# Sparse attention: the softmax weights scaled in place and turned by transposes

## The diff under test

In the sparse attention no diagonals are made. ScalarE multiplies head 0's weights of a unit by the inverse in place, VectorE those of head 1, and TensorE turns both by transposes against the identity. `weights_ready` is the old `diag_ready`. The latent attention keeps its diagonals and its matmuls.

```diff
@@ turn
-        pe.wait_ge(self.diag_ready, 2 * (n + 1))
+        pe.wait_ge(self.weights_ready, 2 * (n + 1))
         for a in range(2):
             at_least(pe, self.pt_ready, 2 * (n - 1) + a + 1)
             for s in range(self.units[n][1] + 1):
-                mm = pe.matmul(self.pr[a][:, s * P:(s + 1) * P], self.p[:, slot, a, s * P:(s + 1) * P], self.diag[:, slot, a, :],
-                               start=True, stop=True)
+                out, weights = self.pr[a][:, s * P:(s + 1) * P], self.p[:, slot, a, s * P:(s + 1) * P]
+                if self.pool_diagonals:
+                    mm = pe.matmul(out, weights, self.diag[:, slot, a, :], start=True, stop=True)
+                else:
+                    mm = pe.transpose(out, weights, self.ident)
             mm.then_inc(self.turned, 1)
@@ vector, after the inverse of unit n-1
             dve.reciprocal(self.inverse[:, slot, :], self.total[:, slot, :]).then_inc(self.inverted, 1)
+            if not self.pool_diagonals:
+                weights = self.p[:, slot, 1, 0:self.width(n - 1)]
+                dve.wait_ge(self.inverted, n)
+                dve.tensor_scalar(weights, weights, self.inverse[:, slot, 1:2], None, ALU.mult).then_inc(self.weights_ready, 1)
@@ scalar, after the exponentials of unit n
             act.wait_ge(self.inverted, n)
-            for a in range(2):
-                act.activation(self.diag[:, slot, a, :], self.ident, ACT.Copy, scale=self.inverse[:, slot, a:a + 1])\
-                    .then_inc(self.diag_ready, 1)
+            weights = self.p[:, slot, 0, 0:self.width(n - 1)]
+            act.activation(weights, weights, ACT.Copy, scale=self.inverse[:, slot, 0:1]).then_inc(self.weights_ready, 1)
```

More of the change, by code:

```diff
@@ L1634 @@
 class StickBreaking:
-    names = ["z_done", "neg_ready", "exp_done", "log_ready", "high_ready", "rest_ready", "soft_ready", "diag_ready", "sum_done",
+    names = ["z_done", "neg_ready", "exp_done", "log_ready", "high_ready", "rest_ready", "soft_ready", "weights_ready", "sum_done",
              "w_ready", "w_masked", "o_done", "o_taken", "copied_consts"]
@@ L1658, in signals @@
         (self.z_done, self.neg_ready, self.exp_done, self.log_ready, self.high_ready, self.rest_ready, self.soft_ready,
-         self.diag_ready, self.sum_done, self.w_ready, self.w_masked, self.o_done, self.o_taken, self.copied_consts) = sems
+         self.weights_ready, self.sum_done, self.w_ready, self.w_masked, self.o_done, self.o_taken, self.copied_consts) = sems
     def at(self, slot):
@@ L1693, in sums @@
         hh, s = self.step(n)
-        pe.wait_ge(self.diag_ready, n + 1)
+        pe.wait_ge(self.weights_ready, n + 1)
         if n == 0:
@@ L1769, in gpsimd @@
                 pool.tensor_tensor(diagonal, diagonal.bitcast(F32), repeat(self.const["before"], 1, 2), ALU.mult)\
-                    .then_inc(self.diag_ready, 1)
+                    .then_inc(self.weights_ready, 1)
             if n:
@@ L2594 @@
 class PairAttention:
-    names = ["scored", "dve_step", "added_ready", "max_ready", "exp_ready", "sum_inverted", "diag_ready", "turned", "pt_ready",
+    names = ["scored", "dve_step", "added_ready", "max_ready", "exp_ready", "sum_inverted", "weights_ready", "turned", "pt_ready",
              "o_done", "o_taken"]
@@ L2617, in signals @@
     def signals(self, *sems):
-        (self.scored, self.dve_step, self.added_ready, self.max_ready, self.exp_ready, self.inverted, self.diag_ready,
+        (self.scored, self.dve_step, self.added_ready, self.max_ready, self.exp_ready, self.inverted, self.weights_ready,
          self.turned, self.pt_ready, self.o_done, self.o_taken) = sems
```

## The computation

```python
score = where(admissible, score, -inf)            # indexer
top_val, top_idx = lax.top_k(score, topk)         # topk = 128 keys per query
kg, vg = gather(k, top_idx), gather(v, top_idx)
logits = einsum('bqhd,bqkhd->bhqk', qb, kg) * HEAD_DIM ** -0.5 + bias
logits = where(valid, logits, -inf)
p = jax.nn.softmax(logits, axis=-1)
return einsum('bhqk,bqkhd->bqhd', p, vg)
```

## Baseline

| | |
|---|---|
| median of 3 runs | 3479.16 us (3472.32 to 3482.79) |
| profiled execution, its span | 3471.81 us, 3470.0 us |
| busy over the span: PE, PEld, DVE, ACT, POOL | 95%, 81%, 67%, 46%, 14% |
| turning in this stage (L2630), 160 matmul records | 23.4 us |
| diagonals on ScalarE (L2698), 32 | 10.9 us, 388 ns each |
| exponentials (L2692), 128 / 256 / 384 / 512 wide | 394 / 500 / 608 / 714 ns each |
| shift on VectorE (L2668), 16 | 7.2 us, 449 ns each |
| GpSimd's additions (L3546), 2 heads x 128 / 256 / 384 / 512 | about 0.73 / 1.28 / 1.81 / 2.35 us each |

### Profiler output for the unedited kernel

The page is one execution under the profiler, slowest core; times in us unless marked ns, Lnnn a source line. Parts: engine busy times, 40 slices in busy tenths (PEclk is TensorE's granted clock), DMA queues, the critical chain, the costliest instruction groups (busy, mean ns, idle before and its releaser), DMA issues. The chain is left out here.

```text
span 3470.0 us, 59568 instructions
## 1 busy us (share of the span) xinstructions
PE 3295.9 (95%) x24514; PEld 2820.8 (81%) x24514; DVE 2335.0 (67%) x3196; ACT 1581.1 (46%) x2553; POOL 482.7 (14%) x399
## 2 busy tenths in 40 slices
PE   8999999899999999999998899998999989989998
PEld 8998676778998799986767699986999756669986
DVE  7877476448885588764845488755886258758852
ACT  5552435236552355524352365525655253645541
POOL 0003113540003000031135300030000100300001
PEclk9999999999999999999999899999999999999999
DMA  4236220012235232452200122442333222122331
GB/s 160 98 130 193 77 67 32 4 50 92 103 131 168 79 110 99 140 176 74 67 27 4 51 104 103 145 153 76 133 110 108 75 76 72 44 78 90 106 112 59
DMA packets 81590, 327.38 MB, mean 94 GB/s; under 512 B 11905, under 2 KB 11905, under 8 KB 65833
## 3 DMA queue, kind: packets, MB, share of 16 engines
q1 hardware_dynamic: 81320, 323.57, 27.4%
HBM read 321.15 MB, written 4.74 MB: 94 GB/s over the span
## 5 line engine op out<-in xcount | busy, mean ns | idle before, releaser
L236 DVE TENSOR_TENSOR w_low<-w_raw,w_high 128x1024 fp32r<-128x1024 f32 (+1 forms) x241 | 340.6, 1413 | 466.3 <-ACT w_high L228 465.3
L228 ACT ACTIVATE w_high<-w_raw 128x1024 fp32r<-128x1024 f32 (+1 forms) x241 | 284.9, 1183 | 551.6 <-PE ffa_ps L254 169.5
L834 DVE TENSOR_TENSOR w_low<-w_raw,w_high 128x1024 fp32r<-128x1024 f32 (+1 forms) x186 | 220.7, 1187 | 20.2 <-ACT w_high L713 10.6
L713 ACT ACTIVATE w_high<-w_raw 128x1024 fp32r<-128x1024 f32 (+1 forms) x186 | 190.2, 1023 | 3.0 <-PE ffa_ps L254 1.6
L252 PE MATMUL mix_proj_ps<-mix_x_high,w_high 128*128 128x512 f32 x416 | 169.8, 408 | 13.6 <-DVE mix_x_low L401 13.5
L253 PE MATMUL mix_proj_ps<-mix_x_low,w_high 128*128 128x512 f32 x416 | 166.2, 400 | 0.0
L254 PE MATMUL mix_proj_ps<-mix_x_high,w_low 128*128 128x512 f32 x416 | 166.0, 399 | 0.0
L252 PE MATMUL ffa_ps<-ffa_hid_high,w_high 128*128 128x512 f32 x352 | 140.9, 400 | 0.6 <-DVE w_low L236 0.6
L252 PE MATMUL b_f_ps<-b_f_hid_high,w_high 128*128 128x512 f32 x352 | 139.5, 396 | 0.5 <-DVE w_low L236 0.5
L254 PE MATMUL b_f_ps<-b_f_hid_high,w_low 128*128 128x512 f32 x352 | 139.2, 395 | 0.0
L253 PE MATMUL b_f_ps<-b_f_hid_low,w_high 128*128 128x512 f32 x352 | 139.2, 395 | 0.0
(11 more groups left out here) (748 smaller groups left out, 10939.9 us busy)
## 6 DMA issues: line engine op xcount, KB each, us to landing
ffa_quarters<-in_ffa_seven SPq DMA_DIRECT2D x40, 1024.0 KB, 4.8
ffb_quarters<-in_ffb_seven SPq DMA_DIRECT2D x40, 1024.0 KB, 4.8
b_f_quarters<-in_ffn_seven SPq DMA_DIRECT2D x40, 1024.0 KB, 4.9
w_raw<-in_mix_in SPq DMA_DIRECT2D x77, 512.0 KB, 3.4
w_raw<-in_ffa_out SPq DMA_DIRECT2D x32, 704.0 KB, 5.4
w_raw<-in_ffb_out SPq DMA_DIRECT2D x32, 704.0 KB, 5.2
w_raw<-in_ffn_out SPq DMA_DIRECT2D x32, 704.0 KB, 4.1
ffa_ada_raw<-in_w_ada SPq DMA_DIRECT2D x80, 256.0 KB, 3.0
```

Source lines behind the costliest of these rows:

```text
L228: act.activation(self.high[:, self.place(n, 0, kt)], self.raw[:, n % SLOTS, :kt * P], ACT.Copy).then_inc(self.rounded, 1)
L236: dve.tensor_tensor(self.low[:, whole], self.raw[:, n % SLOTS, :kt * P], self.high[:, whole].bitcast(F32), ALU.subtract).then_inc(self.spl ...
L713: act.activation(ops.split(group, r)[0], ops.source(group, r), ACT.Copy).then_inc(part_rounded, 1)
L834: dve.tensor_tensor(low, ops.source(group, r), high.bitcast(F32), ALU.subtract).then_inc(part_split, 1)
```

## Measured

The kernel needs nearly the same time, 0.27% more.

The changed kernel takes 3485.57 us (median of 22 runs, 3477.25 to 3490.31) against 3476.87 us for 22 runs of the kernel before: ratio 1.0027, 95% interval 1.002 to 1.0033. That is 8.7 us slower. The profiled execution has a span of 3476.7 us.

What follows compares the result with a forecast made beforehand. TensorE bounds the sparse attention's middle before the change; afterwards VectorE, waiting for GpSimd, sets the pace. +10 us up to the last unit and about 3 us back in the tail sum to +7 us: 3,486 us, range 3,473 to 3,496.

Steps and rivals of the forecast that it cites:

- The wait: Sparse attention, second block: most scalings of the first 13 units wait 0.7 to 2 us for GpSimd's addition.
- VectorE sets the pace: Up to the last unit: some 16 us more, less about 6 us of VectorE's idle time, is +10 us.
- The tail gives some back: After the last unit, with GpSimd done: halved turns give back about 3 us.
- The turning: TensorE's turning of weights in sparse attention: halved, by about 1.0 us per 512-wide unit, 2.6 us for four units.
- the bad case: Every scaling waits a whole GpSimd addition and thinned-out TensorE loses its full clock: 3,495 us.
- The gain that did not come: If the scaling slipped in ahead of GpSimd, the stage gains only some 5 us: 3,474 us.

## Looking back

### Why the prediction was right

**The cause.** The kernel became 0.27% slower (interval 0.20% to 0.33%) because the new VectorE scaling of head 1 waits for GpSimd, whose next addition the shift just before the scaling releases. With the scaling in the form of tensor_scalar that also writes the row's sum, which does not wait, in the same place, the kernel took 0.9999 of the time before (0.9989 to 1.001). In the changed kernel the 16 scalings took 22.5 us; once GpSimd had finished, one took 0.35, 0.42 and 0.49 us for 256, 384 and 512 elements, and a 128-wide tensor_scalar took 0.29 us free of GpSimd, both with the scaling put ahead of the shift and with head 1's diagonal made by VectorE, so 4 x 1.55 = 6.2 us of work and some 16 us of wait.

**The wait was read from the profile before.** The prediction saw that a tiny VectorE tensor_scalar, the shift, took 0.17 us beside an idle GpSimd and 1.17 us inside one of its instructions (the prediction calls it an addition; it is the multiplication by the gate), and inferred the same for the new scaling. This held: thirteen scalings waited, the number that was forecast, by 0.5 to 2.1 us each where 0.7 to 2 had been forecast. The Trainium skill, page "SBUF — State Buffer", section "Who interferes with whom", states that GpSimd and VectorE share a pair of ports, held by whichever begins first for its whole instruction; that tensor_scalar can take them, and any VectorE operation with two SBUF inputs against a GpSimd instruction that reads SBUF; but not the tensor_scalar that also writes its accumulator. No trace shows the ports; the durations agree: 2.42 us for the plain scaling of 128 elements, 2.48 us as tensor_tensor with both operands in SBUF, 0.35 us with the accumulator.

**VectorE sets the pace: right, in size too.** The prediction had some +10 us up to the last unit: 16 us more on VectorE, less 6 us of idle time. In the two profiled executions the time from the first add to the last unit's shift grew from 43.6 to 52.7 us, +9.1 us; four units in the middle took 13.92 us instead of 10.99. Both terms were a little small. The prediction counted 1 us of wait for each of the thirteen, low in its own range; it was 16.3 / 13 = 1.25 us. On the trace, 22.5 us of scalings, 0.9 of it behind the last shift, less 3.6 us that the shifts are shorter, is 18.0 us; and all 7.4 us for which VectorE had waited on TensorE went into it. That sum is 10.6 us, 1.5 more than measured; some 1.0 of this is that the record of the next add begins 0.07 to 0.08 us before that of the scaling ends, 14 times.

**The tail gives some back: right, a little less.** Forecast 3 us; the time from the last shift to the next stage's first ScalarE work fell from 13.60 to 11.39 us, 2.2 us. The turning itself is halved at full clock, 2.05 to 1.09 us for a 512-wide unit; over the whole stage, at the lower clock, it fell from 23.4 to 15.5 us.

**The clock was left out of the sum.** It stood only in the bad case. TensorE's granted clock did fall, to 0.69 and 0.81 in the middle of the stage where it had been 1.00 (a mixture of the two levels, 1.2 and 2.4 GHz), with TensorE idle between units where it had been busy throughout. Inside the stage this probably cost little: VectorE was full at either clock, for 10.65 and 10.69 us of 11 here, and for 10.69 us of 11 at 0.97 and 1.00 with the scaling written as a tensor_tensor, where the kernel was as slow (3485.4 us against 3475.17). Behind the stage, the next one's first eight matmuls took 5.4 us at a clock of 0.71 instead of 3.7 us at 1.00, and ScalarE waited 1.7 us longer for them. The sum is then +9.1 - 2.2 + 1.7 = +8.6 us. The forecast was 10 - 3 = +7 us; the same two terms measured 9.1 - 2.2 = +6.9 us. What brought the clock down stays open. It was not the transposes alone: with the same transposes and no wait it stood at 0.94 and 1.00 (with the scaling ahead of the shift at 0.74 and 0.95). Nor was it TensorE's idle time alone: with the tensor_tensor TensorE was busy for only 7.33 and 7.01 us of 11.

**How much of the agreement is luck.** The forecast of 3,486 us and the measured 3485.57 us lie closer together than the reasoning deserves. The prediction added its 7 us to 3479.16 us, the median of three runs; over 22 runs the kernel before takes 3476.87 us, 2.3 us less, and the change cost 8.7 us, 1.7 more than forecast. The two errors nearly cancel. The traces' +8.6 us beside the medians' 8.7 us are no proof to a microsecond either: they come from one execution of each kernel, and with head 1's diagonal made by VectorE the stage was 7.4 us longer in its one trace, where the medians differ by 5.4 us.

**The gain that did not come.** The prediction said that without the wait the stage would gain only some 5 us, as GpSimd needs nearly all the time itself. With the scaling free of waits the profiled stage was 3.1 us shorter than before (54.1 us from the first add to the next stage, against 57.2), and with head 1's scaling left out 3.3 us. Most of it, 2.4 and 2.0 us, lies behind the last shift; in the middle four units took 11.2 us in both, no less than the 10.99 us before. Neither gain is resolved by the runs (intervals -0.11% to +0.10% and -0.21% to +0.03%). In both, GpSimd was busy for 10.5 us of 11 in the middle. That GpSimd is what holds the stage there is argued from this share; VectorE, its waits for GpSimd included, was busy for 10.58 and 9.80 us of 11, and a faster GpSimd was not tried.

### What to carry to other kernels

Before you hand work to an engine with idle time, look in the timeline for an operation of the same kind on it that now and then is far longer than its size asks for, and at what runs on the neighbouring engine just then. A wait of VectorE for GpSimd hides in the busy time of VectorE, so shares and idle times do not show it; the mean against the shortest of a group does. If a signal releases both engines at once, the collision can come back each time, as it did here with eleven of the thirteen scalings that waited: move the operation ahead of the signal, or use a form that does not wait. Here either took the loss away (0.9995 and 0.9999 of the time before).

### What was not expected of the hardware

Written as a tensor_tensor with both operands in SBUF, the scaling waits for GpSimd like the plain tensor_scalar: 2.48 us for 128 elements, while the add with one operand in PSUM took its usual 1.21 us for 1,024 beside a busy GpSimd. The wait goes both ways: a GpSimd multiplication that takes 1.27 us took 1.32 to 1.39 us when it came behind a plain scaling, and 1.45 to 1.59 us behind the longer tensor_tensor. And a start 0.02 us earlier in the records was enough to have the whole instruction go first.
